# A hybrid decoder block on eight cores: other order of first loads, first additions, second-stage splits and last chunk, with GpSimd taking eight more splits

## What was changed

Six edits, in the order of the program.

1. **First loads, first matmuls.** The first half of unit 0 is loaded ahead of `consts`, the first halves of `xT`'s t = 0 ahead of unit 1, and the last half of unit 1 behind all of t = 0. ScalarE and VectorE follow that order (`end_hi`, `end_lo`), and TensorE runs half 0 unit by unit: four tiles of unit 0, four of unit 1, then again with the second halves. Sixteen matmuls of 512 columns on zeroed data in `kh`, into bank 7, run ahead of them.
2. **First additions.** `gated_rest(2, 0)` and `(2, 1)` are done after additions 1 and 8 and no longer before addition 0. The key parts and sums come later among the 16 additions, and `a22_lo` behind them.
3. **GpSimd.** `lo_by_pool` now also holds for `U_WO` + 4 to 7 and F0 to F3. The raw buffers of F4 to F6 trade places (`RAW_FIRST`).
4. **VectorE at the end of the heads.** Its low part of F5 comes behind the last two heads, `residual(0)` ahead of F6, and F7 behind tile 3 of the gain, together with F8.
5. **The two tables.** Fewer units stand ahead of SiLU and of the turned product: two less at chunk 5, four less from chunk 6 on (6c+7 and 6c+10).
6. **The last chunk.** Its gate/up is done in two halves of 256 columns (128 gate, 128 up), each with its own SiLU, product, transpose and split, and `down` takes feature tile by feature tile: half 0, `turn_gated(9)`, most of half 1, turn of half 0, rest of half 1, `down(9)`, `down(10)` of half 0, turn of half 1, `down(10)` of half 1.

```diff
+WARM = 16
...
-RAW_FIRST = [R_TMP, R_AHEAD, R_AHEAD + 1, R_H, RING[0], RING[1], R_H + 1, RING[2], RING[3]]
+RAW_FIRST = [R_TMP, R_AHEAD, R_AHEAD + 1, R_H, R_H + 1, RING[0], RING[1], RING[2], RING[3]]
...
-BEFORE_SILU = [10, 13, 20, 28] + [min(6 * c + 11, 6 * CHUNKS) for c in range(4, CHUNKS)]
-BEFORE_TURN = [11, 18, 25, 32] + [min(6 * c + 14, 6 * CHUNKS) for c in range(4, CHUNKS)]
+BEFORE_SILU = [10, 13, 20, 28, 35, 39] + [min(6 * c + 7, 6 * CHUNKS) for c in range(6, CHUNKS)]
+BEFORE_TURN = [11, 18, 25, 32, 38, 42] + [min(6 * c + 10, 6 * CHUNKS) for c in range(6, CHUNKS)]
...
 def lo_by_pool(n):
-    return U_Q <= n < U_WO + 4
+    return U_Q <= n <= U_FFN2 + 3
...
+            load_end(0, 0)
             sp.dma_start(consts[:, :], smalls).then_inc(g_in, 16)
...
                     if t == 0 and d == DT // 2:
+                        load_end(1, 0)
+                        load_end(0, 1)
...
+                if t == 0:
+                    load_end(1, 1)
...
+            nc.vector.memset(kh[:, 0, 0:512].bitcast(F32), 0.0).then_inc(const_ready, 1)
...
             gate_product(2, 1)
-            gated_rest(2, 0)
-            gated_rest(2, 1)
             for q in range(16):
                 add_down(q)
                 if q == 1:
+                    gated_rest(2, 0)
+                if q == 4:
                     key_lo(X_T1)
-                if q == 4:
+                if q == 8:
+                    gated_rest(2, 1)
...
-            for step, n in HEAD_STEPS:
+            for step, n in HEAD_STEPS[:-3] + HEAD_STEPS[-2:] + HEAD_STEPS[-3:-2]:
...
+            residual(0)
             lo_part(AFTER_HEADS)
-            residual(0)
-            lo_part(AFTER_HEADS + 1)
             for d in range(DT):
                 if d == 2:
                     residual(1)
                 if d == 4:
+                    lo_part(AFTER_HEADS + 1)
                     lo_part(AFTER_HEADS + 2)
...
+            pe.wait_ge(const_ready, 3)
+            for _ in range(WARM):
+                nc.tensor.matmul(ps[:, 7, :], kh[:, 0, 0:P], kh[:, 0, 0:512], start=True, stop=True)
+            for end in range(2):
+                for g in range(2):
+                    pe.wait_ge(block_lo, LO[("front", "back")[end], g])
+                    for d in range(4 * end, 4 * end + 4):
+                        pe.wait_ge(norms["ffn1"]["lo0"], d + 1)
+                        mm = plain(g, 0, d)
...
+            pe.wait_ge(f2["mul"], CHUNKS - 2)
+            gate_up_half(0, everything)
+            turn_gated(CHUNKS - 2)
+            gate_up_half(1, range(6))
+            turn_gated_half(0)
+            gate_up_half(1, range(6, DT))
+            down(CHUNKS - 2)
+            down(CHUNKS - 1, (0,))
+            turn_gated_half(1)
+            down(CHUNKS - 1, (1,))
```

More of the change, by code:

```diff
@@ L645, in load_half, with load_end @@
                     sp.dma_start(br[:, half_slot(j) + f, :], stream[6 * (j // 2) + 4 + f, :, BACK if j % 2 else FRONT]).then_inc(raw_in[LANE_HALF + j % 3], 16)
+            def load_end(n, end):
+                done = front_in[n] if end == 0 else raw_in[(LANE_GATE, LANE_UP)[n]]
+                sp.dma_start(br[:, UNIT_SLOT[n] + end, :], stream[n, :, (FRONT, BACK)[end]]).then_inc(done, 16)
+            load_end(0, 0)
             sp.dma_start(consts[:, :], smalls).then_inc(g_in, 16)
-            for n in range(2):
-                sp.dma_start(br[:, UNIT_SLOT[n], :], stream[n, :, FRONT]).then_inc(front_in[n], 16)
             for t in range(2):
@@ L714, in _ @@
             lo_part(U_V)
-            for n in range(U_V + 1, U_FFN2):
-                if lo_by_pool(n):
-                    lo_part(n)
+            for n in range(U_V + 1, U_FFN2 + 4):
+                lo_part(n)
                 if n == U_WO + 3:
@@ L2043, in turn_gated, with gate_up_half, turn_gated_half, down @@
                 mm.then_inc(f2["turn"], 1)
-            def down(c):
-                pe.wait_ge(f2["lo"], c + 1)
-                last = c == CHUNKS - 1
-                for half, f in ((0, 0), (0, 1), (1, 0), (1, 1)) if last else ((0, 0), (1, 0), (0, 1), (1, 1)):
+            def gate_up_half(f, ds):
+                c = CHUNKS - 1
+                for d in ds:
+                    n = gate_up_unit(c, d // 2)
+                    if d % 2 == 0:
+                        wait_lo(pe, n)
+                    i = gain_place(d)
+                    hi, lo = (split_buf(n, high)[:, (d % 2) * 512:(d % 2 + 1) * 512].rearrange("p (a n) -> p a n", n=2 * P)[:, :, f * P:(f + 1) * P]
+                              for high in (True, False))
+                    mm = three(ps[:, 4 + f, 0:2 * P].rearrange("p (a n) -> p a n", n=P), mh[:, i, :], ml[:, i, :], hi, lo,
+                               d == 0, d == DT - 1)
+                if ds[-1] == DT - 1:
+                    mm.then_inc(f2["gu"], 1)
+            def turn_gated_half(f):
+                pe.wait_ge(f2["mul"], CHUNKS + f)
+                pe.wait_ge(f2["lo"], CHUNKS - 2 + f)
+                nc.tensor.transpose(last_turned(f), y[:, f, :], ident[:, :]).then_inc(f2["turn"], 1)
+            def down(c, parts=range(2)):
+                last = c == CHUNKS - 1
+                if not last:
+                    pe.wait_ge(f2["lo"], c + 1)
+                for f, half in ((f, half) for f in parts for half in range(2)):
+                    if last:
+                        pe.wait_ge(f2["lo"], CHUNKS + f)
                     n, s = down_unit(c, f), slice(half * 512, (half + 1) * 512)
@@ L2055, in down @@
                         mm.then_inc(f2["down"], 1)
-            for c in range(CHUNKS):
+            for c in range(CHUNKS - 1):
                 if c >= 2:
```

104 lines of the change are left out of this document (66 added, 38 removed).

## The computation

```python
h = h + 0.5 * _swiglu(_rms(h, ffn1_norm), ffn1_w_gate, ffn1_w_up, ffn1_w_down)     # D_FF = 2816
u = _rms(h, mix_norm) @ w_in                                                       # q, k, v, conv a, conv gate
q, k = _rms(q, q_norm), _rms(k, k_norm)                                            # 8 heads of 64
attn = dilated causal attention over windows 128/1, 512/4, 2048/16, mixed by log-sum-exp
conv = silu(_layernorm(depthwise_conv_31(a * sigmoid(gate))))
h = h + concat(attn, conv) @ w_out
h = h + 0.5 * _swiglu(_rms(h, ffn2_norm), ffn2_w_gate, ffn2_w_up, ffn2_w_down)
```

## The kernel as it stood

| | us |
|---|---|
| time before, median of 3 runs (lowest, highest) | 731.7 (730.78, 732.46) |
| the profiled execution: device time | 731.08 |
| its span, slowest core (core 5); spans of all cores | 729.3; 726.1 to 729.3 |
| PE busy, share of the span | 706.2, 97% |
| DVE, ACT, POOL busy | 610.6 (84%), 335.3 (46%), 50.3 (7%) |
| bytes moved by DMA, mean rate | 88.52 MB, 121 GB/s |

### One profiled run, no edit

How to read it: one execution, slowest core, us unless ns; L and a number is a source line. 1 busy time by engine, 2 the same in 40 slices (tenths; PEclk the granted TensorE clock), 3 DMA queues, 4 the chain that set the end, 5 groups by cost and what they waited for, 6 DMA issues and landing times.

```text
span 729.3 us, 10993 instructions; the slowest of 8 cores (726.1 to 729.3 us)
## 1 busy us (share of the span) xinstructions
PE 706.2 (97%) x4175; PEld 666.9 (91%) x4175; DVE 610.6 (84%) x1060; ACT 335.3 (46%) x484; POOL 50.3 (7%) x32
## 2 busy tenths in 40 slices
PE   3999999999999999999999999999999999999987
PEld 3999999999999999999999999999888878788766
DVE  4889898979989797988979798899996469799873
ACT  6764333323233332332333232397413748887762
POOL 0020000000000000000000000006920500000000
PEclk9999999999999999999999999999999999999999
DMA  8542032332313133331323232417630528999991
GB/s 229 155 102 72 4 114 58 87 86 65 109 31 88 58 88 87 88 83 33 88 58 93 81 102 40 121 50 213 205 115 1 146 58 244 304 275 332 335 317 38
DMA packets 32468, 88.52 MB, mean 121 GB/s; under 512 B 3616, under 2 KB 5920, under 8 KB 32416
## 3 DMA queue, kind: packets, MB, share of 16 engines
q1 hardware_dynamic: 32272, 87.46, 41.7%
q10 hardware_dynamic: 144, 0.36, 0.2%
HBM read 87.28 MB, written 0.52 MB: 120 GB/s over the span
## 4 chain that ended last, share of the span: by engine, by line
PE 76%; DVE 10%; DMA 8%; issue 2%; ACT 2%; POOL 2%; SPq 0%; DVEq 0%; ACTq 0%; POOLq 0%
PE ps L1643 25%; PE ps L1645 24%; PE ps L1644 24%; DMA h<-in_stream 5%; DVE wl L1111 3%; DMA wraw<-in_stream 2%; POOL wl L693 1%; DVE xl L1111 1%; DMA h<-in_xT 1%; ACT wh L744 1%; DVE acc L584 1%; PE ps L1928 1%; DVE xl L1130 1%; PE ps L1956 1%; DVE xraw L1201 0%
## 5 line engine op out<-in xcount | busy, mean ns | idle before, releaser
L1643 PE MATMUL ps<-xoh,bh 128*128 128x352 f32 x604 | 196.5, 325 | 11.0 <-DVE xol L1130 11.0
L1645 PE MATMUL ps<-xoh,bl 128*128 128x352 f32 x604 | 195.0, 323 | 0.0
L1644 PE MATMUL ps<-xol,bh 128*128 128x352 f32 x604 | 194.9, 323 | 0.0
L1643 PEld LDWEIGHTS ps<-xoh,bh 128*128 128x128 f32 x604 | 114.3, 189 | 11.0 <-issue 11.0
L1643 PE MATMUL ps<-kh,bh 128*128 128x352 f32 x376 | 121.5, 323 | 1.7 <-DVE h L1182 1.5
L1644 PE MATMUL ps<-kl,bh 128*128 128x352 f32 x376 | 121.1, 322 | 0.0
L1645 PE MATMUL ps<-kh,bl 128*128 128x352 f32 x376 | 120.8, 321 | 0.0
L1645 PEld LDWEIGHTS ps<-xoh,bl 128*128 128x128 f32 x604 | 114.5, 190 | 0.0
L1644 PEld LDWEIGHTS ps<-xol,bh 128*128 128x128 f32 x604 | 114.5, 190 | 0.0
L1182 DVE SCALAR_TENSOR_TENSOR h<-ps,h 128x352 f32<-128x352 f32 x176 | 84.8, 519 | 15.9 <-PE ps L1645 15.9
L1643 PEld LDWEIGHTS ps<-kh,bh 128*128 128x128 f32 x376 | 70.6, 188 | 3.3 <-issue 2.2
(11 more groups left out here) (260 smaller groups left out, 1280.9 us busy)
## 6 DMA issues: line engine op xcount, KB each, us to landing
wraw<-in_stream SPq DMA_DIRECT2D x48, 512.0 KB, 6.9
br<-in_stream SPq DMA_DIRECT2D x69, 256.0 KB, 4.4
h<-in_stream SPq DMA_DIRECT2D x26, 512.0 KB, 11.3
br<-in_stream SPq DMA_DIRECT2D x24, 512.0 KB, 4.5
ahead<-in_stream SPq DMA_DIRECT2D x12, 512.0 KB, 10.9
a<-in_stream SPq DMA_DIRECT2D x19, 256.0 KB, 5.3
tmp<-in_stream SPq DMA_DIRECT2D x6, 512.0 KB, 9.2
h<-in_xT SPq DMA_DIRECT2D x8, 352.0 KB, 7.6
```

Of the source, the lines that this page charges most:

```text
L1643: nc.tensor.matmul(o, lhs_hi, rhs_hi, start=start, stop=False)
L1644: nc.tensor.matmul(o, lhs_hi, rhs_lo, start=False, stop=False)
L1645: return nc.tensor.matmul(o, lhs_lo, rhs_hi, start=False, stop=stop)
```

## Forecast, written ahead of the run

TensorE is gapless for the 350 us seven-product scheme, so only gaps around it give time. Terms -0.3 - 1.35 + 0.8 - 3.65 + 0.1 = -4.4 gave 727.3 against the median 731.7; range 726.0 to 728.6, with rivals 725.0 to 729.4.

## Timing with the edit

The kernel needs nearly the same time, 0.33% less.

| | us |
|---|---|
| before, median of 15 runs | 730.8 |
| after, median of 15 runs (lowest) | 728.7 (727.67) |
| ratio after / before, 95% interval | 0.9967 [0.9957, 0.9977] |
| the profiled execution of after: device time; span | 727.9; 725.6 (core 0) |

The change makes the kernel 0.33% faster, 2.4 us by the ratio. Forecast were 4.4 us.

The account below looks back on a forecast made before the run.

Parts of the forecast that it names:

- own sign of being wrong: Waits for wl or DMA in the last chunks, GpSimd splits well above 2.4 us, or 0.29 us matmuls after 23 us.
- First loads and first matmuls: At the start: earlier loads and half 1 work give -0.3 us; the sixteen matmuls and clock level give nothing by themselves.
- rival 3: At the start: TensorE waits about 2 us for the addition of squares, clock falls to 1.2 GHz; +1.7, 729.0; chance 0.06.
- The order of the loads: At the start: last half unit lands where x landed, so ScalarE starts half 1 earlier; 0.3 us, between 0 and 0.5.
- First additions: First down projections: TensorE's waits of 0.91 and 0.23 us close; -1.35 us, between -1.0 and -1.5.
- GpSimd and the end of the heads: End of heads: F4's split waits for GpSimd by exclusion, gain tile 4 comes late; +0.8 us, between -0.2 and +1.0.
- The two tables: Last chunks: the turned product's answer comes sooner and all gaps at chunks 6 to 8 close; -3.65 us, between -2.0 and -4.05.
- Last chunk: Last chunk: 256-column matmuls cost +0.3, the exposed wait shrinks some 0.2; +0.1 us, between -0.4 and +0.6.

Follow-up runs that it names:

- e4: The kernel before with edit 1 alone (order of first loads, half 0 unit by unit, sixteen matmuls on zeroed data): median 731.94 us, ratio to before 1.0022.
- e11: The kernel after with edit 1 undone as a whole: median 726.65 us, ratio to before 0.9944.
- e2: The kernel after plus ten 512-column matmuls on zeroed data (the filler) ahead of the statistics of half 0: median 726.51 us, ratio to before 0.9946.
- e12: The kernel after, statistics of half 0 and transposes of the scales one tile later, GpSimd's list as before, no filler: 726.1 us, ratio to before 0.9938.
- e1: The kernel after without its sixteen matmuls on zeroed data, new order of loads kept: median 726.95 us, ratio to before 0.9948.
- e10: The kernel before with edit 2 alone (order of the first additions): ratio to before 0.9982.
- e7: e2 with GpSimd's list as before, so VectorE has the eight splits again: median 725.34 us, ratio to before 0.9924.
- e5: e2 with GpSimd's list ending at F1 instead of F3, VectorE splitting F2 and F3 itself: 725.76 us, ratio to before 0.9927.
- e9: The kernel before with edit 5 alone (the two tables): median 727.31 us, ratio to before 0.9950.
- e8: e2 with edit 6 undone (last chunk in one piece of 512 columns): median 726.67 us, ratio to before 0.9940.
- e6: e5 with F7's low part ahead of the gain, as in the kernel before: 725.32 us, ratio to before 0.9922.
- e3: The kernel after with the statistics of half 0 and the transposes of the scales two tiles later: 744.9 us, no ratio given.

## Review

### Why the prediction was right and wrong

The sign and the range held (727.3 forecast, 728.7 measured, range to 729.4), but of the 4.4 us forecast only 2.4 came. The range held with some luck: it was laid from a median of 731.7, and the ratio times 731.7 is 729.3, just inside. The prediction's own sign of being wrong, matmuls of 0.29 us after 23 us, did show. By its own steps:

- **First loads and first matmuls, -0.3: wrong, in sign too.** The step that failed is the sentence that the sixteen matmuls, the memset and the clock level "give nothing by themselves, since a wait of 2 us stands between them and the statistics". The wait was taken for a cushion that absorbs what comes early. It was 2.78 us, and in it the clock fell back. Edit 1 costs 1.6 us on top of before (e4) and 1.7 within after (e11), the scaled gate is 1.1 later on the mean and 2.1 to 2.5 on the three worst cores (forecast: 0.3 earlier, near 28; measured 29.6). Some 1.5 us of the kernel's time are the clock's (e2). That was rival 3, with the right mechanism and nearly the right price (+1.7 on the sum by its working), at a chance of 0.06. It was put so low on one row, 1.81 us of idleness late in the kernel after which the pace held. One row at another place is no bound: e12 has a fall after 1.66 us and none after 1.92. The wait itself was forecast at 2 us and was 2.8.
- **The order of the loads**: worth 0.3 by the prediction, nothing that the times of e1 and e11 can tell. By the marks it costs 0.4 behind the scaled gate, in the second wait for an addition of squares, a wait that the prediction didn't look at.
- **First additions, -1.35: right.** 1.3 by e10's ratio, 1.5 in the stretch behind the scaled gate in e10 and e11. The 1.15 in after's trace is that less the 0.4 of the new order.
- **GpSimd and the end of the heads, +0.8: right in size and reason, not in place.** F4 waits for GpSimd's end and takes 2.58 us; undoing the list gives 0.8 in the middle and 1.2 by the medians (e7). But the prediction had the 0.8 us at gain tile 4, and the wait there is 0.41 to 0.42 with the exclusion (after) and without it (e5, e7). What the exclusion costs is the wait of 0.85 for the last heads, which e5 and e7 don't have. The middle scatters by 0.4 and more between profiles of the same code, so single differences such as +0.3 say little: its mean is 551.4 in the four kernels with the old heads (before, e4, e9, e10), 552.2 in the five with the new ones and GpSimd's long list (after, e1, e2, e8, e11), 551.2 in the three with the new order and the short list or part of the long one (e5, e7, e12). So the term is +0.8, all of it the list's; the new order of VectorE by itself, with F7 behind gain tile 3, costs nothing (e6 says the same of F7), though a wait of 0.4 stands there. The Trainium skill, "SBUF — State Buffer", section "Who interferes with whom", has the two engines exclude each other for a whole instruction, and the trace agrees: 2.58 against 1.23.
- **The two tables, -3.65: right.** 3.45 in the last stage with edit 6 in it, 3.65 by e9's ratio. No new wait stands at the stream.
- **Last chunk, +0.1: right** within what e8 can tell.
- **The sum.** -1.35 + 0.8 - 3.65 + 0.1 = -4.1 is what e11 has (0.9944, 4.1 us). With edit 1's +1.6 as e4 has it, without any other edit, it is -2.5, and the result is -2.4.

**A better version.** e7 (the filler in the wait, GpSimd's list as before) takes 725.3 us, 0.9924 of before: 5.6 us less than before and 3.1 less than after. e6 is its equal. After without edit 1 and with GpSimd's old list, which by e11 and e7 should do as well with less code, wasn't run.

### What to carry to other kernels

A wait of TensorE is not always a cushion: whoever makes the work ahead of it faster makes the wait longer, and on some cores the clock then falls in it and the next stage pays. So either fill the wait with matmuls on zeros (e2) or leave the work ahead of it as slow as it is (e1, e11); later work of the stage in the wait is no safe way, as e3 and e12 show. Look at the next wait too, and read the pitch of the matmuls behind each wait on all cores. Work moved to an idle engine is free only if it has ended when the engine it relieves must deliver the next result that is waited for; here the two excluded each other.
